# Attention in a decoder layer: exp on one key tile of 512 columns instead of two, with four score banks and five P buffers

**Trace summary.** The page is one execution under the profiler, slowest core; times in us unless marked ns, Lnnn a source line. Parts: engine busy times, 40 slices in busy tenths (PEclk is TensorE's granted clock), DMA queues, the critical chain, the costliest instruction groups (busy, mean ns, idle before and its releaser), DMA issues.

```text
span 1082.5 us, 15227 instructions; the slowest of 8 cores (1075.4 to 1082.5 us)
## 1 busy us (share of the span) xinstructions
PE 925.7 (86%) x5140; PEld 441.4 (41%) x5237; DVE 700.0 (65%) x739; ACT 528.0 (49%) x722; POOL 299.8 (28%) x280
## 2 busy tenths in 40 slices
PE   1279986999888967987687599999999999999997
PEld 0134443544333434435343244444444444444443
DVE  4758544788866767768499777777777777232222
ACT  1034445888684555546478554444444444311111
POOL 5520000110002454348022134444444443100000
PEclk9679997999998988989799799999999999999999
DMA  9955005667231600204577134444522220143331
GB/s 184 176 157 127 2 5 81 96 92 127 1 1 30 127 11 2 40 1 79 118 243 223 78 49 78 79 78 79 78 40 39 39 39 12 59 156 117 117 115 61
DMA packets 40170, 87.52 MB, mean 81 GB/s; under 512 B 7792, under 2 KB 8048, under 8 KB 39840
## 3 DMA queue, kind: packets, MB, share of 16 engines
q0 software_dynamic: 21456, 41.59, 24.6%
q1 hardware_dynamic: 18640, 44.95, 14.8%
HBM read 111.12 MB, written 16.79 MB: 118 GB/s over the span
## 4 chain that ended last, share of the span: by engine, by line
PE 71%; DVE 11%; issue 8%; ACT 5%; DMA 3%; SPq 1%; POOL 1%; DVEq 0%; another core or an unknown queue 0%; ACTq 0%; POOLq 0%
PE ps L1317 28%; PE ps L1393 14%; PE ps L420 6%; PE ps L799 6%; PE ps L344 5%; PE ps L435 4%; ACT sb_ptf L497 3%; DMA sb_KZ<-wada 3%; PE ps L811 2%; DVE sb_BIGA L506 2%; DVE sb_x1C L1253 2%; DVE sb_Ym L1093 1%; PE ps L1215 1%; PE ps L352 1%; DVE sb_h0C L1263 1%
## 5 line engine op out<-in xcount | busy, mean ns | idle before, releaser
L1317 PE MATMUL ps<-sb_BIGA,sb_AR 128*128 128x512 bf16 x1380 | 304.0, 380 | 1.5
L1350 DVE SCALAR_TENSOR_TENSOR sb_AR<-ps,sb_smalls,sb_AR 128x1024 f32<-128x1024 f32 (+2 forms) x176 | 225.7, 1283 | 84.8 <-ACT sb_AR L1326 75.7
L1317 PEld LDWEIGHTS ps<-sb_BIGA,sb_AR 128*128 128x128 bf16 x1408 | 138.1, 98 | 166.9 <-issue 1.9
L1326 ACT ACTIVATE sb_AR<-ps,sb_smalls 128x1024 f32<-128x1024 f32 x88 | 106.0, 1204 | 158.5 <-PE ps L1317 158.5
L497 ACT ACTIVATE sb_ptf<-ps 128x1024 bf16<-128x1024 f32 (+2 forms) x160 | 134.3, 894 | 37.8 <-PE ps L424 16.7
L1393 PE MATMUL ps<-sb_wd,sb_G 128*128 128x512 bf16 x690 | 151.4, 379 | 0.7
L609 DVE RECIPROCAL sb_BCE<-ps 64x512 f32<-64x512 f32 x32 | 107.4, 3355 | 50.6 <-PE ps L435 44.7
L1304 POOL TENSOR_TENSOR sb_G<-sb_AR 128x2048 bf16<-128x2048 f32 x22 | 99.7, 4530 | 70.4 <-DVE sb_AR L1350 70.4
L420 PE MATMUL ps<-sb_AR,sb_KZ 128*128 128x512 bf16 (+3 forms) x311 | 89.6, 357 | 26.5 <-DMA sb_KZ<-sb_ptf 12.7
L1393 PEld LDWEIGHTS ps<-sb_wd,sb_G 128*128 128x128 bf16 x704 | 68.9, 98 | 83.1
L1429 DVE SCALAR_TENSOR_TENSOR sb_BIGA<-ps,sb_ssE,sb_BCE 128x1024 f32<-128x1024 f32 x16 | 20.5, 1284 | 109.8 <-ACT sb_ssE L1422 109.8
(11 more groups left out here) (169 smaller groups left out, 1174.1 us busy)
## 6 DMA issues: line engine op xcount, KB each, us to landing
sb_AR<-wup POOLq DMA_DIRECT2D x44, 256.0 KB, 3.7
sb_OT<-xT SPq DMA_DIRECT2D x4, 2048.0 KB, 16.2
sb_wa<-wada POOLq DMA_DIRECT2D x32, 256.0 KB, 3.7
sb_xtC<-x SPq DMA_DIRECT2D x16, 512.0 KB, 4.6
x1s<-sb_x1C SPq DMA_DIRECT2D x16, 512.0 KB, 5.3
sb_BIGA<-x1s SPq DMA_DIRECT2D x16, 512.0 KB, 4.9
out<-sb_BIGA SPq DMA_DIRECT2D x16, 512.0 KB, 2.9
sb_FW<-wfm POOLq DMA_DIRECT2D x24, 256.0 KB, 7.5
```

Of the source, the lines that this page charges most:

```text
L1317: ii = pe.matmul(PS[4 * (w % 2) + blk], W[w % 4][:, kc * 128:(kc + 1) * 128], hblk(kc, blk), start=(kc == 0), stop=(kc == 7))
L1326: act.activation(ACC[w % 3][:, hf * 1024:(hf + 1) * 1024], PSALL[:, o + hf * 1024: o + (hf + 1) * 1024], AF.Identity, bias=smalls[:, C_FCB ...
L1350: dve.scalar_tensor_tensor(ACC[w % 3][:, lo:hi], PSALL[:, o + lo - sh: o + hi - sh], smalls[:, C_FCW + ch * 3 + tap: C_FCW + ch * 3 + tap ...
```

**Timings so far.**

| what | us |
|---|---|
| time, median of 3 runs (1087.95 to 1090.46) | 1087.96 |
| the profiled execution's own time | 1084.06 |
| its span, slowest core | 1082.5 |
| first to last start of an exp (L497) in the trace | 172.3 to 330.7 |
| exp, L497, 160 of them, busy | 134.3 |
| score matmuls, L420, busy | 89.6 |
| PV matmuls, L435, busy | 84.9 |
| reciprocals, L609, 32 of them, busy | 107.4 |

**Computes.**

```python
def fox_attention(q, k, v, log_f):
    F = jnp.cumsum(log_f.astype(jnp.float32), axis=-1)
    scale = dh ** -0.5
    for i in range(S // Q_BLOCK):
        q0, q1 = i * Q_BLOCK, (i + 1) * Q_BLOCK
        s = jnp.einsum('bhqd,bhkd->bhqk', q[:, :, q0:q1], k[:, :, :q1]) * scale
        s = s + F[:, :, q0:q1, None] - F[:, :, None, :q1]
        mask = (q0 + jnp.arange(Q_BLOCK))[:, None] >= jnp.arange(q1)[None, :]
        p = jax.nn.softmax(jnp.where(mask, s, -jnp.inf), axis=-1)
        outs.append(jnp.einsum('bhqk,bhkd->bhqd', p.astype(v.dtype), v[:, :, :q1]))
...
h = rmsnorm(x, g_pre_mix) * (1 + sc1) + sh1      # sh, sc, gt: six vectors of silu(c) @ w_ada + b_ada
z = h @ w_in                                     # heads of attention and of the mLSTM
mix = concat(fox_attention(...), mlstm(...)) @ w_out
x = x + gt1 * rmsnorm(mix, g_post_mix)
x = x + gt2 * rmsnorm(ffn(x), g_post_ffn)
```

**Change tried.** Each group now holds one key tile, apart from the last two tiles of the diagonal (256 and 128 columns), which still share one. A block of 4, 8, 12 or 16 key tiles makes 3, 7, 11 or 15 groups instead of 2, 4, 6 or 8: 288 exps instead of 160, 224 of them 512 columns wide and 64 of them 384. The four score banks are used singly, so TensorE issues the scores of group g + 4 when exp g is done. P has five buffers of 512 columns in place of three of 1024. The matmuls and their columns are the same. The adaLN chunks follow every fifth group instead of every third.

```diff
-                        for j in range(0, 4 * qb, 2):
-                            groups.append((h, b, [(j, 0, 512, 0), (j + 1, 512, 512, 0)]))
-                        groups.append((h, b, [(4 * qb, 0, 512, 0), (4 * qb + 1, 512, 384, 128)]))
+                        for j in range(4 * qb + 1):
+                            groups.append((h, b, [(j, 0, 512, 0)]))
+                        groups.append((h, b, [(4 * qb + 1, 0, 384, 128)]))
                         groups.append((h, b, [(4 * qb + 2, 0, 256, 256), (4 * qb + 3, 256, 128, 384)]))
...
-                    return g % 3 == 1 and g // 3 < 32
+                    return g % 5 == 1 and g // 5 < 32
...
-                    return PSALL[:, (g % 2) * 1024:(g % 2) * 1024 + 1024]
+                    return PS[g % 4]
...
-                PT = [PTA[:, i * 1024:(i + 1) * 1024] for i in range(3)]
+                PT = [PTA[:, i * 512:(i + 1) * 512] for i in range(5)]
...
-                    for g in range(2):
+                    for g in range(4):
                         pe_scores(g)
                     for g in range(len(groups)):
-                        if g + 2 < len(groups):
-                            pe_scores(g + 2)
+                        if g + 4 < len(groups):
+                            pe_scores(g + 4)
                         pe_pv(g)
                         if mod_due(g):
-                            pe_mod(16 + g // 3, 7)
+                            pe_mod(16 + g // 5, 7)
...
-                    if g >= 2:
-                        pe.wait_ge(s_exp, g - 1)
+                    if g >= 4:
+                        pe.wait_ge(s_exp, g - 3)
...
-                        i = pe.matmul(PS[4 + b % 3][:, q0:q0 + nq], v_ones(h, j), PT[g % 3][:, off:off + nq],
+                        i = pe.matmul(PS[4 + b % 3][:, q0:q0 + nq], v_ones(h, j), PT[g % 5][:, off:off + nq],
...
-                        act.activation(PT[g % 3][:, 0:width(g)], scores(g)[:, 0:width(g)], AF.Exp).then_inc(s_exp, 1)
+                        act.activation(PT[g % 5][:, 0:width(g)], scores(g)[:, 0:width(g)], AF.Exp).then_inc(s_exp, 1)
```

**Estimate beforehand.** ScalarE was taken to bound attention, TensorE close behind: 164 us of exps + 4.5 + 4 us of waits = 172.5 us against 159, about 13 us longer, nothing after the barrier changed; 1101 us, range 1094 to 1109.

**Outcome.** Faster: a run takes 0.8% less time than it did.

The changed kernel took 1080.73 us (median; the kernel before 1087.95 us), a ratio of 0.992 with a 95% interval of 0.9893 to 0.9946: about 7 us faster, where 13 us slower was forecast. The interval leaves out 1, but the change is under 2%, which counts as "same" in the forecast's chances; and the kernel before, measured again for the experiments, took 1084.17 us. Two of its five runs (1163.73 and 1219.30 us) fell in a slower state, in which the cores of one die show a lower clock; slow runs are left out of every ratio here. The spans of the two profiled executions differ by less, 1082.5 and 1079.2 us. In the profile attention runs from 171.8 us to the end of the last exp at 327.2 us, 155 us in place of 159.

The account below looks back on a forecast made before the run.

Parts of the forecast that it names:

- the depth: In attention, four score banks keep three tiles waiting for ScalarE; most of the 15 us of waits for score matmuls should go.
- the price of an exp: ScalarE in attention: 512-column exps at about 593 ns, from a line through three widths; total 164 us, 26 us more.
- stalls and clock: Attention waits that stay: 4.5 us with unseen releaser, plus 3 to 5 us for the falling clock and the start.
- It was said not to delay: VectorE in attention: less busy than ScalarE, so it should not delay; no time was added.
- The way out that was named: Strongest way to not slower: 512-column exp nearer 0.54 us, no stall, attention 152 us, kernel about 1082 us; faster 0.03, same 0.03.

**Why the prediction was wrong.**

**Main cause of the outcome.** Four score banks keep the next tile waiting, and exps that find it waiting overlap. So the 288 small exps keep ScalarE busy for 137.3 us, 3 us more than the 160 large ones (134.3 us), where 26 us more were forecast; and its waits within attention fell from 24.6 to 18.2 us. With two banks, and the exps just as small, they start 0.61 us apart instead of 0.48, ScalarE is busy for 159.4 us and waits 23.1 us, and the kernel takes 1109.42 us, not 1080.73. Smaller pieces alone lose; the depth makes them pay.

**The step that failed: the price of an exp.** The prediction took the records of the three old widths (1022, 917 and 486 ns), drew a line through them, and priced a 512-column exp at 593 ns, 224 x 0.593 + 64 x 0.486 = 164 us of ScalarE's time. The 593 ns is right for the record of a lone exp (597 ns with two banks, where ScalarE's busy time of 159.4 us is also near the forecast). It is not what an exp occupies in a full queue: there the next one starts after 0.48 us, after one of 384 columns 0.37 us. At these prices the total would be 224 x 0.48 + 64 x 0.37 = 131 us; the busy time measured, with the places where the queue wasn't full, is 137.3 us, 27 us under the forecast. The overlap could be read from the trace of before: there too the next exp started 0.92 us after one with a record of 1.02 us, and the records added up to 137.7 us where the line was busy for 134.3.

The Trainium skill, in "ScalarE: Activation LUTs", section "What ACT_TABLE_LOAD costs", says that back-to-back ACTIVATEs overlap by about 93 ns. This case's trace agrees for 1024 columns (1.02 - 0.92 = 0.10 us) and shows 0.12 us for 512 (0.60 - 0.48). "Perfetto Trace Analysis" in the Trainium skill, section "Per-instruction lifecycle: what the profiler-reported window actually captures", says that a ScalarE record runs to the acknowledgement of its last write, while the next instruction may begin its reads earlier. The overlapping records fit that; no run here separates the parts of one.

**The mechanism that held: the depth.** The forecast said that four banks would take away most of the waits for score matmuls, and they did. With a stall late in attention removed from both kernels (by writing four small vectors in 32-byte pieces), ScalarE waits 16.1 us within attention for the old exps and 1.6 us for the new ones, and is busy 133.8 and 136.1 us: 14.5 us less waiting against 2.3 us of dearer exps. From first to last start of an exp it is 149.4 and 136.6 us.

**The term that was too small: stalls and clock.** 8.5 us were set aside for waits that stay. In the profiled execution it was 18.2 us. The largest part follows a write of four vectors to HBM in 4096 pieces of 4 bytes: ScalarE stands still for 5.3 us, TensorE's granted clock falls to 0.50 (its 1.2 GHz level) from 284 to 300 us, after 4 us in which TensorE was busy for 0.04 us, and 34 exps are done in 32 us instead of 71. In pieces of 32 bytes this is gone, and the changed kernel takes 1063.02 us. The kernel before, with the same write, takes 1074.13 us. So the change is worth 11.1 us without the stall. With it, it is worth about 7 us, or 3.4 if the second measurement of the kernel before (1084.17 us) is taken: a part of the gain is given back there. The errors in price (27 us too much) and in waits (10 us too little) add up to the 17 us by which the forecast length of attention, 172.5 us, missed 155.5.

**VectorE.** It was said not to delay. That holds until the stall is gone: then its blocks, 4.18 us each, follow one another without a pause near the end, and it starts the last scaling 6 us after the last exp starts. Attention as a whole gains 11.4 of the 12.8 us that the exps gained; VectorE keeps the other 1.4.

**The way out that was named** (a 512-column exp of 0.54 us and no stall, kernel at 1082 us) came near the time, with chances of 3% each for faster and same. That it came so near is luck: the exp was cheaper than that (0.48 us), and the waits that it put at nothing were 18.2 us.

What stays open: how the small pieces hold up ScalarE and TensorE, which the profile marks only as an unseen releaser, and why they cost the changed kernel more. A clue is that packets that load instructions took 8 to 10 us around the end of this write, two in the changed kernel and one in the one before, and 0.9 us with the larger pieces; that ScalarE waited for them isn't shown. The five P buffers and the new spacing of the adaLN chunks were also in the kernel with two banks, which lost, so they don't make the gain alone; whether the depth needs them wasn't tried. Nor was a deeper queue with the old pair exps: the score, output and adaLN tiles already fill PSUM's eight banks.

**What to carry to other kernels.**

Price an instruction that will run back to back from the distance between starts in a full stretch, not from its record: sums of records over the busy time of a line tell at once that they overlap. Cutting work into smaller pieces is then cheap if the freed buffers make the queue deeper, and dear if not; so decide size and depth together. Before forecasting a gain, look for the engine that comes next (here VectorE, at 134 us) and for stretches in which several engines stand still together, since they can take part of the gain back.

**What the runs showed of the hardware.**

- An exp of 512 columns from PSUM has a record of 0.60 us alone, but starts every 0.48 us when tiles wait; after one of 1024 the next starts after 0.92 us. Per column the large one is only 4% cheaper (0.90 against 0.94 ns).
- Records in a full queue grow: the mean record of the 512-column exp is 597 ns with two score banks and 732 ns with four, where the work is faster.
- Four writes of 4 KB each in 4-byte pieces cost the changed kernel 17.7 us (1080.73 to 1063.02) and the one before 10.0 us (1084.17 to 1074.13), on engines that do not wait for them. Packets that load instructions took 10.1 us instead of 0.9 beside them. "DMA: Bandwidth & Descriptors" in the Trainium skill, section "Rules for kernel authors", advises to rearrange a transfer whose last dimension isn't contiguous, since it becomes one descriptor per element. The runs agree that the small pieces are the cost.
